# A quarter of the first modulation on TensorE, and a third pass whose transposes go through the spatial banks

## The chip, the cores and the metric

The program runs on all 8 NeuronCores of one Trainium2 chip, each with its own requests and no exchange between them. Each core has TensorE (PE, with its weight loads shown as PEld), VectorE (DVE), ScalarE (ACT), GpSimd (POOL) and the issuing engine SyncE (SP); the last two and ACT start DMA transfers. The metric is the device time of the slowest core in microseconds (us). Matrix results land in PSUM, here four tiles A, B, C and D of two 2-KB banks each (half a tile: D0 and D1); DVE and ACT read them from there.

## The reference, cut to what matters

Two layers over 4096 latent rows and 1024 context rows per core, 1024 channels wide:

```
per layer l: shift, scale, gate = split(silu(cond) @ w_ada[l] + b_ada[l], 3)
             h = rmsnorm(x) * (1 + scale) + shift
             x = x + gate * rmsnorm(mixer_l(h))
layer 0:     mixer = [latent attention * silu(gate_a) | pooling * silu(gate_b)] @ w_out
layer 1:     u, v, g = split(h @ w_in, 3);  u = gelu(u);  v = layernorm(gelu(v))
             mixer = (u * spatial(v) * silu(g)) @ w_out     (spatial: a 128x128 mix of positions, 4 groups)
```

cond has two rows per core: its own latent condition and the one shared by the context.

## The kernel before, in words

The rows are taken in 10 blocks of 512 (8 latent, 2 context), four tiles of 128 rows each. The order on every engine is written out by hand; engines meet through semaphores, each engine runs its own list in order, and SP issues nearly all loads and stores in the order of its list.

**Set-up (0 to about 90 us).** SP loads 16 tiles `adas` of 128 output channels of `w_ada[0]` (512 KB each) through 8 slots. For each, `gemv_one` (line 1399) on DVE multiplies it with the two condition rows, which PE has spread over all partitions, and sums along the row: 32 DVE instructions for shift and scale of layer 0. Meanwhile ACT squares the first four row tiles `X`, POOL takes the roots and DVE scales them (line 1353). POOL issues the loads of `W_in`, first 448 columns, then 1024 more (lines 1885, 1889), behind waits on the DVE's progress. When the latter have landed, SP issues the inputs of two weight foldings, `piT` (2 MB) last, and the second of them (line 804) ends the set-up.

**First pass (to 394 us).** Per block: transposes, projections, gates, pooling input, queries and keys; POOL sums the pooling windows (`pool_sums`), DVE finishes them in `mix_b` (lines 1387, 1390).

**Attention (to 1125 us).** Rounds of two steps; a step is 128 queries' scores against 256 keys (line 836), the rotary part (846), exp on ACT, and values (902). Side work takes a place in the rotation of A, B, C: at the end of a unit DVE normalises, PE transposes (863), DVE copies (1538), PE multiplies by the value weights (872), DVE gates (1551). `mix_b(NB - 1)`, the pooling of the last block, stands in DVE's list one round after the first unit's end. SP's list has the context queries' loads (line 572) behind the store of that block, and the first loads of the third pass six rounds before the last.

**Third pass (to the end).** Per block b: `v_rows` (4 products, line 1012) and, mixed in, `out_one` of block b+1 (4, line 959), `gate_c` (4, line 986), `spatial` (8 small products through D0 and D1, line 1028), `turn_x1` of block b+1 (32 transposes, line 975), `u_first` and `u_next` of block b+1 (4, lines 996 and 986), `out_two` (4, line 1040). A product here is 16 matmuls of 128x512. `u_first` waits within its loop for each pair of the eight slices of `h2` that DVE (`even_fill2`, 1656) and ACT (`odd_fill2`) make from the transposes. The products take A, B, C in turn through `group()`, which waits until the reader of three products earlier has freed the tile. DVE's list holds `x1_rows` (1636, 1640), `x1_norm` (1647, into `TB3`, from which the transposes read), the layer norm of v (1666 to 1677), `gate_sg` and `gate_u` (1685, 1694), `mix_c` (1702, 1708) and `y_scale` (1718, 1721). POOL makes all inverse roots from sums by ACT's squares.

Of the kernel before, what the change touches and what calls it, by code (L numbers as in the profile page):

```python
# [8 lines left out]
F32 = mybir.dt.float32  # L9
# [20 lines left out]
def build_program():  # L30
# [16 lines left out]
    w_adaT = din("w_adaT", [2, 24, 128, D])  # L47
    b_adaT = din("b_adaT", [128, 2, 24])
# [49 lines left out]
    with ExitStack() as es:  # L98
# [78 lines left out]
        crow1 = at(su_crow, "crow1", [1, 2, D], F32)  # L177
        piT = at(su_pit, "piT", [128, 4, D], F32)
# [146 lines left out]
        s_sb = sem("o_turned")  # L325
        s_sbe = sem("o_turned_copied")
# [140 lines left out]
        fill_order = [(bank_o, t) for t in range(8)] + [(bank_t, i) for i in range(2)] + [(bank_u, i) for i in range(4)]  # L467
        for b in range(NB):
# [8 lines left out]
            if more:  # L477
                fill_order += [(bank_t, 2 * b + 2 + i) for i in range(2)]
                fill_order += [(bank_u, 4 * b + 4 + i) for i in range(4)]
            fill_order += [(bank_w, 4 * b + t) for t in range(4)]  # L480
        for k, (tab, n) in enumerate(fill_order):
            tab[n] = k % 3

        def sync_program(sp):
# [5 lines left out]
            for a in range(16):  # L490
                if a >= 8:
                    sp.wait_ge(s_ada, a - 7)
                sp.dma_start(out=adas[a % 8][:], in_=w_adaT[0, 8 * (a % 2) + a // 2]).then_inc(s_as[a % 8], 16)
                if a == 4:
                    load_x(0)
                    load_x(1)
                if a == 5:
                    load_x(2)
                if a == 6:
                    load_x(3)  # L500
                if a == 7:
# [8 lines left out]
                    sp.dma_start(out=identF[:], in_=ident_d).then_inc(s_cst, 16)  # L510
# [90 lines left out]
            for n in range(NR + 6):  # L601
# [28 lines left out]
                if n == NR - 6:  # L630
# [43 lines left out]
        def tensor_program(pe):  # L674
# [8 lines left out]
            for j in range(2):  # L683
# [4 lines left out]
                freed[GN[j]] = (s_ada, 16)  # L688
# [275 lines left out]
            def turn_x1(b):  # L964
                for i in range(2):
                    g = group()
                    assert g == bank_t[2 * b + i]
                    if i == 0:
                        pe.wait_ge(s_tb3, 4 * b + 4)
                    for half in range(2):  # L970
                        f = 2 * i + half
                        for cc in range(2):
                            for t in range(4):
                                o0 = half * 1024 + cc * 512 + t * 128
                                ins = pe.transpose(GRPT[g][:, o0:o0 + 128],
                                                   TB3[:, t, (2 * f + cc) * 128:(2 * f + cc + 1) * 128], ident[:])
                        ins.then_inc(s_t3, 1)
                    freed[GN[g]] = (s_h3v, 2 * b + i + 1)
                    freed[GN[g] + "a"] = (s_h3a, 2 * b + i + 1)
# [52 lines left out]

            def out_two(b, t):
                g = group()
                n = 4 * b + t
                if t == 0:
                    pe.wait_ge(s_mt, 8 * b + 8)
# [16 lines left out]
            turn_x1(0)  # L1054
# [5 lines left out]
            for b in range(NB):  # L1060
# [19 lines left out]
                spatial(b, 4)  # L1080
                if more:
                    u_next(b + 1, 1)
                spatial(b, 5)
                if more:
                    u_next(b + 1, 2)
                spatial(b, 6)
                spatial(b, 7)
                if more:
                    u_next(b + 1, 3)
                for t in range(4):  # L1090
                    out_two(b, t)

        def scalar_program(act):
# [7 lines left out]
            act.wait_ge(s_cond, 16)  # L1101
            go(crow1[:], crow1[:], AF.Silu).then_inc(s_csilu, 1)

# [36 lines left out]
            for t in range(4):  # L1140
                square_x(0, t)
            even_fill(0, 1)
# [96 lines left out]
            def odd_fill2(b, f):  # L1239
                j = cj(b)  # L1240
                act.wait_ge(s_t3, 4 * b + f + 1)
                src = GRPT[bank_t[2 * b + f // 2]]
# [51 lines left out]
            for b in range(NB):  # L1294
# [12 lines left out]
                if rows:  # L1307
                    x1_square(m + 1)
                    out_square(m + 2)
# [15 lines left out]
        def vector_program(v):  # L1325
# [68 lines left out]
            def gemv_one(a, j):  # L1394
                if j == 0:
                    hold()
                elif a >= 1:
                    v.wait_ge(s_ada, a)
                ins = v.scalar_tensor_tensor(out=junk1[j][:], in0=adas[a % 8][:], scalar=1.0, in1=AB[j][:], op0=ALU.mult,
                                             op1=ALU.mult, accum_out=modc[:, 0, 8 * (a % 2) + a // 2, j:j + 1])  # L1400
# [9 lines left out]
            for a in range(16):  # L1410
                if a >= 3:
                    v.wait_ge(s_as[a % 8], 16 * (a // 8 + 1))
                    gemv_one(a, 0)
                gemv_one(a, 1)
                if 10 <= a < 14:
                    norm_x(0, a - 10)
            v.wait_ge(s_cst, 128)
            v.wait_ge(s_ada, 16)
# [642 lines left out]
```

## Time and profile before

| | |
|---|---|
| times shown | 2026.07 us median of 3 (1964.19 to 2113.96) |
| the profiled execution | 1943.21 us, span of its slowest core 1941.6 us |
| the eight cores in it | 1935.4 to 1941.6 us, mean granted clock 0.981 to 0.983 |
| busy in the span | PE 1814.8 us (93%), DVE 929.9 (48%), ACT 1021.8 (53%), POOL 361.0 (19%) |
| the chain that ended last | PE 72%, DVE 9%, issue 6%, POOL 6%, DMA 3%, ACT 2% |

A busy PE is a sum of pipelined matmuls whose ends are modelled, so two neighbours can overlap by a fraction of a microsecond; the distance from start to start is the time that one takes in a row of equals. In a timeline row the brackets give the idle time of the engine before it and what ended that.

### The profile page before, as it was taken

To read this page: it belongs to the slowest core of one execution; us is meant where nothing else is said; L and a number is where in the kernel's file an instruction comes from. 1 tells how busy PE (TensorE), PEld (TensorE's weight loads), DVE (VectorE), ACT (ScalarE), POOL (GpSimd) and SP (SyncE) were. 2 spreads that over 40 slices of the span, in tenths; PEclk is the share of its full clock that TensorE was granted. 3 is DMA by queue.
4 is the path that set the end of the run, shared out by engine and by line. 5 is a ranking of instruction groups with operands and counts; after the bars stand their busy time and mean duration, and the time that the engine had idled before them with its cause. 6 is when DMAs were issued, how large, how long until landed. Compare 5 with 4: busy or idle time off the path is not lost.

```text
span 1941.6 us, 36061 instructions; the slowest of 8 cores (1935.4 to 1941.6 us)
## 1 busy us (share of the span) xinstructions
PE 1814.8 (93%) x12721; PEld 922.4 (48%) x12721; DVE 929.9 (48%) x1388; ACT 1021.8 (53%) x1350; POOL 361.0 (19%) x570
## 2 busy tenths in 40 slices
PE   1899999979999999999999989999999999999996
PEld 0544545435555555555555544444444444444442
DVE  7256666532333333211111145566675676766756
ACT  1465556467777777777777743333343333333421
POOL 1134545350000000000000021213122131231210
PEclk9999999999999999999999999999999999999997
DMA  9845443227654344110100050203112032030211
GB/s 254 205 143 140 143 144 120 86 65 185 143 112 104 75 107 116 55 36 13 39 10 7 10 157 1 87 23 109 54 56 87 22 109 87 23 104 18 75 44 44
DMA packets 62001, 165.60 MB, mean 85 GB/s; under 512 B 8706, under 2 KB 26114, under 8 KB 61570
## 3 DMA queue, kind: packets, MB, share of 16 engines
q1 hardware_dynamic: 56546, 149.41, 25.2%
q0 software_dynamic: 5280, 13.90, 5.0%
q8 instruction: 107, 1.75, 0.4%
q14 instruction: 66, 0.54, 0.1%
q10 hardware_dynamic: 2, 0.01, 0.0%
HBM read 131.82 MB, written 45.36 MB: 91 GB/s over the span
## 4 chain that ended last, share of the span: by engine, by line
PE 72%; DVE 9%; issue 6%; POOL 6%; DMA 3%; ACT 2%; DVEq 0%; SPq 0%; POOLq 0%; ACTq 0%
PE ps_D L902 13%; PE ps_B L732 5%; PE ps_A L732 5%; PE ps_C L836 4%; PE ps_A L836 4%; PE ps_B L836 4%; POOL sb_rt L1798 3%; PE ps_D L722 3%; PE ps_A L1040 3%; PE ps_C L846 3%; PE ps_A L846 2%; PE ps_B L846 2%; PE ps_B L1040 2%; PE ps_C L1040 2%; DVE sb_sg L1685 2%
## 5 line engine op out<-in xcount | busy, mean ns | idle before, releaser
L902 PE MATMUL ps_D<-sb_KR,sb_P 128*128 128x129 bf16 x4416 | 302.8, 220 | 0.3 <-ACT sb_P L1096 0.3
L902 PEld LDWEIGHTS ps_D<-sb_KR,sb_P 128*128 128x128 bf16 x4416 | 260.9, 97 | 79.8 <-issue 74.5
L1096 ACT ACTIVATE sb_P<-ps_C 128x1024 bf16<-128x1024 f32 x187 | 190.9, 1021 | 65.4 <-PE ps_C L846 61.2
L1096 ACT ACTIVATE sb_P<-ps_A 128x1024 bf16<-128x1024 f32 x185 | 188.9, 1021 | 66.8 <-PE ps_A L846 65.7
L1096 ACT ACTIVATE sb_P<-ps_B 128x1024 bf16<-128x1024 f32 x180 | 183.7, 1021 | 57.9 <-PE ps_B L846 55.8
L1796 POOL TENSOR_SCALAR sb_rt<-sb_ms 128x1 f32<-128x1 f32 x120 | 48.7, 406 | 886.3 <-ACT sb_sq L1097 765.2
L836 PE MATMUL ps_C<-sb_QA,sb_KT 128*128 128x512 bf16 x374 | 111.5, 380 | 8.5 <-DVE sb_onT L1538 7.4
L836 PE MATMUL ps_A<-sb_QA,sb_KT 128*128 128x512 bf16 x370 | 109.9, 378 | 4.0 <-ACT sb_P L1096 1.8
L1798 POOL TENSOR_TENSOR sb_rt<-sb_rt,sb_mhalf 128x1 f32<-128x1 f32 x160 | 108.5, 678 | 23.7
L732 PE MATMUL ps_A<-sb_hT,sb_W_in 128*128 128x512 bf16 x480 | 108.5, 379 | 0.5 <-ACT sb_W_in L1096 0.5
L836 PE MATMUL ps_B<-sb_QA,sb_KT 128*128 128x512 bf16 x360 | 106.9, 378 | 2.0 <-DVE sb_R L1595 1.1
L732 PE MATMUL ps_B<-sb_hT,sb_W_in 128*128 128x512 bf16 x480 | 108.5, 379 | 0.0
L1526 DVE RECIPROCAL sb_rcp<-ps_D 128x4 f32<-128x4 f32 x40 | 7.3, 183 | 204.2 <-PE ps_D L902 204.2
L986 PE MATMUL ps_C<-sb_h,sb_Wi 128*128 128x512 bf16 x384 | 86.8, 379 | 1.0 <-DVE sb_tmp L1636 0.9
L986 PE MATMUL ps_A<-sb_h,sb_Wi 128*128 128x512 bf16 x368 | 83.2, 379 | 0.3
L1702 DVE SCALAR_TENSOR_TENSOR sb_svt<-ps_D,sb_lngc,sb_R 128x512 f32<-128x512 f32 x80 | 59.7, 746 | 49.4 <-PE ps_D L1028 49.4
L986 PE MATMUL ps_B<-sb_h,sb_Wi 128*128 128x512 bf16 x368 | 83.2, 379 | 0.2
L1097 ACT ACTIVATE sb_sq3x<-sb_Y 128x1024 bf16<-128x1024 f32 x40 | 42.3, 1057 | 74.8 <-DVE sb_Y L1640 74.7
L732 PEld LDWEIGHTS ps_B<-sb_hT,sb_W_in 128*128 128x128 bf16 x480 | 47.0, 98 | 56.6
L732 PEld LDWEIGHTS ps_A<-sb_hT,sb_W_in 128*128 128x128 bf16 x480 | 46.6, 98 | 54.4 <-issue 0.6
L846 PE MATMUL ps_C<-sb_QP,sb_KP 64*128 64x512 bf16 x374 | 72.3, 383 | 0.0
L846 PE MATMUL ps_A<-sb_QP,sb_KP 64*128 64x512 bf16 x370 | 71.4, 383 | 0.0
(240 smaller groups left out, 3018.2 us busy)
## 6 DMA issues: line engine op xcount, KB each, us to landing
sb_X<-xs SPq DMA_DIRECT2D x32, 512.0 KB, 9.3
sb_adar<-w_adaT SPq DMA_DIRECT2D x32, 512.0 KB, 6.4
sb_Y<-xs SPq DMA_DIRECT2D x32, 512.0 KB, 5.2
ys<-sb_Y SPq DMA_DIRECT2D x32, 512.0 KB, 3.1
sb_adas<-w_adaT SPq DMA_DIRECT2D x16, 512.0 KB, 12.0
sb_Wi<-w_inc POOLq DMA_DIRECT2D x8, 768.0 KB, 9.7
sg_d<-sb_sgA SPq DMA_DIRECT2D x10, 512.0 KB, 5.1
qa_d<-sb_qab SPq DMA_DIRECT2D x10, 512.0 KB, 3.1
```

What stands on the lines that cost most here:

```text
L722: ins = pe.matmul(Db[:, o0:o0 + 448], hT[b % 2][:, k, t * 128:(t + 1) * 128], W_in[:, k, 0:448], start=(k == 0), stop=(k == 7))
L732: ins = pe.matmul(bank[:, cc * 512:(cc + 1) * 512], W_in[:, k, w0_:w0_ + 128], hT[b % 2][:, k, :], start=(k == 0), stop=(k == 7))
L836: pe.matmul(S[:, half * 512:(half + 1) * 512], KT[:, 2 * d["pair"] + half, :], qa, start=True, stop=False)
L846: ins = pe.matmul(S[:, half * 512:(half + 1) * 512], KP[half * 64:(half + 1) * 64, d["pair"], :], QP[d["qs"]][half * 64:(half + 1) * 64, h ...
L902: ins = pe.matmul(DbO[:, c // 2, c % 2, 0:129], pb[:, half * 512 + c * 128:half * 512 + (c + 1) * 128], KR[:, 2 * d["pair"] + half, 0:129] ...
L986: ins = pe.matmul(GRP[g][:, cc * 512:(cc + 1) * 512], Wi[:, k, w0_:w0_ + 128], h2[:, k, :], start=(k == 0), stop=(k == 7))
L1040: ins = pe.matmul(GRP[g][:, nb * 512:(nb + 1) * 512], us[:, k, t * 128:(t + 1) * 128], Wc[:, k, nb * 512:(nb + 1) * 512], start=(k == 0), ...
L1096: return act.activation(out=out, in_=in_, func=func, scale=scale, bias=bias)
L1097: return act.activation(out=out, in_=in_, func=func, scale=scale, accum_out=accum)
L1702: v.scalar_tensor_tensor(out=svt[j % 2][:].rearrange("p (t n) -> p t n", t=4), in0=Db[:, (j % 2) * 512:(j % 2) * 512 + 512].rearrange("p ( ...
L1796: link(g.tensor_scalar(out=out, in0=in_, scalar1=EPS, scalar2=None, op0=ALU.add))
L1798: g.tensor_tensor(out=out, in0=out, in1=mhalf[:, 0:width], op=ALU.pow).then_inc(done, 1)
```

## The change

In the set-up, 4 of the 16 `adas` tiles (the last four of scale) are replaced by four loads of the same 512 KB in another layout (`w_adaC`), and PE makes the products: eight float32 matmuls into D0, an ACT copy, four transposes into D1, a second ACT copy into `modc`. DVE's share falls from 32 to 24 instructions. The other 12 tiles pass through slots 0 to 3 and then 4 to 7; the last four of them, and what SP issues after them, wait for PE's product. The condition rows are loaded a second time by columns (`condc`) and both loads are awaited ahead of the first Silu. In attention `mix_b(NB - 1)` stands three rounds later in DVE's list, and the first loads of the third pass eight rounds earlier in SP's. In the third pass the transposes are split: the first 16 go to D0 and D1 ahead of the last gate product, the other 16 take one turn of A, B, C instead of two; every `spatial` but the last block's stands behind `u_first`; `mix_c` is split into `mix_in` and `mix_out`, run in pairs behind all `gate_u`; the first `out_two` runs over k outermost with a wait per k; some steps change places on ACT, DVE and POOL.

```diff
@@ SP, set-up
-            for a in range(16):
-                if a >= 8:
-                    sp.wait_ge(s_ada, a - 7)
-                sp.dma_start(out=adas[a % 8][:], in_=w_adaT[0, 8 * (a % 2) + a // 2]).then_inc(s_as[a % 8], 16)
-                if a == 4:
+            for a in range(12):
+                if 4 <= a < 8:
+                    sp.wait_ge(s_ada, a - 3)
+                if a == 8:
+                    sp.wait_ge(s_pg, 1)
+                slot = a % 4 if a < 8 else a - 4
+                sp.dma_start(out=adas[slot][:], in_=w_adaT[0, ADA_ORDER[a]]).then_inc(s_as[slot], 16)
+                if a == 3:
+                    sp.dma_start(out=identF[:], in_=ident_d).then_inc(s_id2, 16)
+                    for i in range(4):
+                        sp.dma_start(out=adas[4 + i][:].rearrange("p (k n) -> p k n", k=2), in_=w_adaC[i]
+                                     ).then_inc(s_as[4 + i], 16)
                     load_x(0)
                     load_x(1)
+                if a == 4:
+                    load_x(2)
                 if a == 5:
-                    load_x(2)
-                if a == 6:
                     load_x(3)
...
             sp.wait_ge(s_wg, 64)
+            sp.wait_ge(s_pg, 2)
...
-                if n == NR - 6:
+                if n == NR - 14:
@@ PE, set-up
+            pe.wait_ge(s_csilu, 2)
+            for k in range(8):
+                if k % 2 == 0:
+                    pe.wait_ge(s_as[4 + k // 2], 16)
+                ins = pe.matmul(Db[0:2, 0:512], csl[:, k, :], adas[4 + k // 2][:, (k % 2) * 512:(k % 2) * 512 + 512],
+                                start=(k == 0), stop=(k == 7))
+            ins.then_inc(s_pg, 1)
+            pe.wait_ge(s_pgc, 1)
+            pe.wait_ge(s_id2, 16)
+            for c in range(4):
+                ins = pe.matmul(Db[:, 512 + 2 * c:514 + 2 * c], grow[:, c * 128:(c + 1) * 128], identF[0:2, 0:2],
+                                start=True, stop=True)
+            ins.then_inc(s_pg, 1)
@@ PE, third pass
+            def turn_first(b):
+                take("D0")
+                take("D1")
+                pe.wait_ge(s_tb3, 4 * b + 4)
+                turn_two(b, 0, DbT)
...
+            def turn_second(b):
+                g = group()
+                turn_two(b, 2, GRPT[g])
...
+            def out_two_first(b):
+                g = group()
+                for k in range(8):
+                    pe.wait_ge(s_mt, 8 * b + k + 1)
+                    for nb in range(2):
+                        ins = pe.matmul(GRP[g][:, nb * 512:(nb + 1) * 512], us[:, k, 0:128],
+                                        Wc[:, k, nb * 512:(nb + 1) * 512], start=(k == 0), stop=(k == 7))
...
-                gate_c(b, 0)
-                gate_c(b, 1)
-                spatial(b, 0)
-                gate_c(b, 2)
-                spatial(b, 1)
+                for i in range(3):
+                    gate_c(b, i)
+                    if not more and i >= 1:
+                        spatial(b, 2 * i - 2)
+                        spatial(b, 2 * i - 1)
+                if more:
+                    turn_first(b + 1)
                 gate_c(b, 3)
-                spatial(b, 2)
                 if more:
-                    turn_x1(b + 1)
-                spatial(b, 3)
-                if more:
+                    turn_second(b + 1)
                     u_first(b + 1)
-                spatial(b, 4)
...
-                for t in range(4):
+                    for i in range(1, 4):
+                        spatial(b, 2 * i - 2)
+                        spatial(b, 2 * i - 1)
+                        u_next(b + 1, i)
+                    spatial(b, 6)
+                    spatial(b, 7)
+                else:
+                    for j in range(4, 8):
+                        spatial(b, j)
+                out_two_first(b)
+                for t in range(1, 4):
                     out_two(b, t)
@@ ACT, set-up and third pass
+            act.dma_start(out=csl[:], in_=condc).then_inc(s_cond, 16)
+            act.wait_ge(s_cond, 32)
             go(crow1[:], crow1[:], AF.Silu).then_inc(s_csilu, 1)
+            go(csl[:], csl[:], AF.Silu).then_inc(s_csilu, 1)
...
+            act.wait_ge(s_pg, 1)
+            go(grow[:], Db[0:2, 0:512], AF.Identity).then_inc(s_pgc, 1)
+            act.wait_ge(s_pg, 2)
+            go(modc[:, 0, 12:16, :].rearrange("p k j -> p (k j)"), Db[:, 512:520], AF.Identity).then_inc(s_pgc, 1)
...
@@ ACT, odd_fill2 (DVE's even_fill2 likewise, for f == 0)
                 act.wait_ge(s_t3, 4 * b + f + 1)
+                if b >= 1 and f == 1:
+                    act.wait_ge(s_gg, 4 * b)
...
+                    out_square(m + 2)
                     x1_square(m + 1)
-                    out_square(m + 2)
...
-                for i in range(1, 4):
+                for i in range(1, 3):
                     gate_tanh(b, i)
                 if more:
                     odd_fill2(b + 1, 1)
+                gate_tanh(b, 3)
+                if more:
                     odd_fill2(b + 1, 3)
@@ DVE
-                if r == first_end + 1:
+                if r == first_end + 4:
                     mix_b(NB - 1)
...
                     x1_norm(b + 1, 0)
+                    x1_rows(b + 1, 2)
                 v_norm(b, 3)
                 if rows:
+                    x1_rows(b + 1, 3)
                     x1_norm(b + 1, 1)
-                    x1_rows(b + 1, 2)
-                    x1_rows(b + 1, 3)
                     x1_norm(b + 1, 2)
...
-                mix_c(b, 0)
+                if not more:
+                    mix_pair(b, 0)
                 gate_sg(b, 2)
                 gate_u(b, 2)
-                mix_c(b, 1)
                 if more:
                     even_fill2(b + 1, 0)
+                    even_fill2(b + 1, 2)
+                else:
+                    mix_pair(b, 2)
                 gate_sg(b, 3)
-                if more:
-                    even_fill2(b + 1, 2)
                 gate_u(b, 3)
-                for j in range(2, 8):
-                    mix_c(b, j)
+                for j in range(0 if more else 4, 8, 2):
+                    mix_pair(b, j)
@@ POOL
-            g.wait_ge(s_ada, 5)
+            g.wait_ge(s_ada, 4)
             g.dma_start(out=W_in[:, :, 0:448], in_=w_in_g[:, :, 0:448]).then_inc(s_wst, 16)
             root_x(0)
-            g.wait_ge(s_ada, 8)
+            g.wait_ge(s_ada, 6)
...
                     root_one(0, m + 1, s_wq3, s_wr)
-                    root_one(1, m + 1, s_x1q, s_x1r)
+                    root_one(0, m + 2, s_wq3, s_wr)
                 v_root(b, 3)
                 if rows:
-                    root_one(0, m + 2, s_wq3, s_wr)
+                    root_one(1, m + 1, s_x1q, s_x1r)
                     root_one(0, m + 3, s_wq3, s_wr)
```

## Rows read from the trace of the kernel before

**Rows 1.** The chain that ended last, in time: start us, us, what.

```profile
33.19 27.23 DMA sb_W_in<-w_in_g
63.21 16.40 DMA sb_piT<-w_piT
...
1165.59 5.30 PE ps_B L996 x16
...
1290.57 6.41 PE ps_B L996 x16
...
1844.89 5.30 PE ps_C L996 x16
```

**Rows 2.** Timeline of PE at one block boundary: start us, us, engine, line.

```profile
1507.56 3.62 PE L986 MATMUL ps_B<-sb_h,sb_Wi 128*128 128x512 bf16 x16
...
1518.62 3.62 PE L986 MATMUL ps_B<-sb_h,sb_Wi 128*128 128x512 bf16 x16
1522.07 0.39 PE L1028 MATMUL ps_D<-sb_W_sT,sb_vh 128*128 128x128 bf16 x4
1522.30 1.06 PE L975 MATMUL ps_C<-sb_ident,sb_TB 128*128 128x128 bf16 x16
1524.05 1.05 PE L975 MATMUL ps_A<-sb_ident,sb_TB 128*128 128x128 bf16 x16 [0.70 <-DVE sb_sg L1685]
...
1528.58 5.17 PE L996 MATMUL ps_B<-sb_h,sb_Wi 128*128 128x512 bf16 x16 [2.63 <-DVE sb_sg L1685]
```

**Rows 3.** Busy time per window: engines, then PEclk, DMA share, GB/s.

```profile
20.00:30.00 10.00, 0.00 (x0) 0.00 (x0) 10.00 (x19) 2.30 (x4) 2.21 (x3) 1.00 0.83 256
45.00:60.00 15.00, 8.56 (x53) 5.64 (x54) 10.08 (x21) 3.69 (x8) 0.00 (x0) 1.00 1.08 159
...
445.00:1125.00 680.00, 675.14 (x6552) 370.60 (x6549) 164.46 (x341) 506.88 (x521) 8.59 (x16) 1.00 0.31 72
...
1448.00:1452.00 4.00, 2.27 (x6) 0.88 (x7) 3.83 (x7) 0.00 (x0) 0.00 (x0) 0.73 0.02 4
```

**Rows 4.** Timeline of DVE, then of ACT, at the boundary of Rows 2.

```profile
1508.15 0.81 DVE L1677 TENSOR_SCALAR sb_vh<-sb_vg,sb_bag,sb_rt 128x1024 bf16<-128x1024 f32 x1 [1.95 <-POOL sb_rt L1798]
...
1518.50 0.75 DVE L1647 TENSOR_SCALAR sb_TB<-sb_Y,sb_rt 128x1024 bf16<-128x1024 f32 x1
...
1526.21 0.99 DVE L1656 TENSOR_SCALAR sb_h<-ps_C,sb_Gc,sb_modc 128x512 bf16<-128x512 bf16 x2
...
1522.39 1.02 ACT L1096 ACTIVATE sb_th<-ps_B 128x1024 f32<-128x1024 f32 x1 [2.65 <-PE ps_B L986]
1523.45 1.45 ACT L1096 ACTIVATE sb_h<-ps_C,sb_modc,sb_Gc 128x512 bf16<-128x512 bf16 x2
```

**Rows 5.** Timeline of PE at the first block boundary.

```profile
1213.05 3.61 PE L996 MATMUL ps_A<-sb_h,sb_Wi 128*128 128x512 bf16 x16 [1.49 <-DVE sb_sg L1685]
```

**Rows 6.** Timeline of PE, then of DVE, in the last block.

```profile
1916.07 5.98 PE L1040 MATMUL ps_A<-sb_Wc,sb_us 128*128 128x512 bf16 x16 [3.33 <-DVE sb_us L1708]
...
1915.23 0.69 DVE L1708 TENSOR_TENSOR sb_us<-sb_svt,sb_us 128x512 bf16<-128x512 f32 x1 [0.17 <-DVE sb_svt L1702]
```

**Rows 7.** Start of attention: PE, DVE, SP timelines; landing of two QP loads.

```profile
432.81 1.01 PE L836 MATMUL ps_C<-sb_QA,sb_KT 128*128 128x512 bf16 x2 [7.39 <-DVE sb_onT L1538]
...
436.70 0.59 PE L836 MATMUL ps_A<-sb_QA,sb_KT 128*128 128x512 bf16 x2
...
447.98 0.59 PE L836 MATMUL ps_C<-sb_QA,sb_KT 128*128 128x512 bf16 x2
...
436.32 1.79 SPq L572 DMA_DIRECT2D sb_QP<-qp_d  x4
...
DMA to landing us min/median/max: 4.5/5.4/6.4
```

**Rows 8.** Timeline of PE at the end of attention.

```profile
1127.64 3.61 PE L959 MATMUL ps_A<-sb_Wo,sb_MX 128*128 128x512 bf16 x16 [2.24 <-DMA sb_MX<-ma_d]
```

**Rows 9.** Timeline of DVE in the set-up: one weight product.

```profile
50.11 1.21 DVE L1399 SCALAR_TENSOR_TENSOR sb_junk<-sb_adas,ps_B 128x1024 bf16<-128x1024 f32 x1
```

More of the change, by code:

```diff
@@ L47, in build_program @@
     w_adaT = din("w_adaT", [2, 24, 128, D])
+    w_adaC = din("w_adaC", [4, 128, 2, 512])
+    condc = din("condc", [128, 8, 2])
     b_adaT = din("b_adaT", [128, 2, 24])
@@ L325, in build_program @@
         s_sb = sem("o_turned")
+        s_id2 = sem("ident_f32")
+        s_pg = sem("ada_rows_product")
+        s_pgc = sem("ada_rows_copied")
         s_sbe = sem("o_turned_copied")
@@ L466, in build_program @@
         bank_o, bank_u, bank_v, bank_g, bank_w, bank_t = {}, {}, {}, {}, {}, {}
-        fill_order = [(bank_o, t) for t in range(8)] + [(bank_t, i) for i in range(2)] + [(bank_u, i) for i in range(4)]
+        fill_order = [(bank_o, t) for t in range(8)] + [(bank_t, 0)] + [(bank_u, i) for i in range(4)]
         for b in range(NB):
@@ L477, in build_program @@
             if more:
-                fill_order += [(bank_t, 2 * b + 2 + i) for i in range(2)]
+                fill_order.append((bank_t, b + 1))
                 fill_order += [(bank_u, 4 * b + 4 + i) for i in range(4)]
@@ L482, in build_program @@
             tab[n] = k % 3
+        ADA_ORDER = (0, 8, 1, 9, 2, 10, 3, 11, 4, 5, 6, 7)
         def sync_program(sp):
@@ L962, in out_one, with turn_two @@
                 freed[GN[g]] = (s_wf, n + 1)
[L964 to L972, printed above, removed]
-                            for t in range(4):
[L974 to L979, printed above, removed]
+            def turn_two(b, f0, dst):
+                for half in range(2):
+                    f = f0 + half
+                    for cc in range(2):
+                        for t in range(4):
+                            o0 = half * 1024 + cc * 512 + t * 128
+                            ins = pe.transpose(dst[:, o0:o0 + 128],
+                                               TB3[:, t, (2 * f + cc) * 128:(2 * f + cc + 1) * 128], ident[:])
+                    ins.then_inc(s_t3, 1)
+            def turn_first(b):
[3 more added lines that the diff above has]
+                turn_two(b, 0, DbT)
+                freed["D0"] = (s_h3v, 2 * b + 1)
+                freed["D1"] = (s_h3a, 2 * b + 1)
+            def turn_second(b):
+                g = group()
+                assert g == bank_t[b]
+                turn_two(b, 2, GRPT[g])
+                freed[GN[g]] = (s_h3v, 2 * b + 2)
+                freed[GN[g] + "a"] = (s_h3a, 2 * b + 2)
             def wide(c0, i, b):
@@ L1053, in tensor_program @@
                 out_one(1, t)
-            turn_x1(0)
+            turn_first(0)
+            turn_second(0)
             pe.wait_ge(s_wi, 128)
@@ L1398, in gemv_one @@
                     v.wait_ge(s_ada, a)
-                ins = v.scalar_tensor_tensor(out=junk1[j][:], in0=adas[a % 8][:], scalar=1.0, in1=AB[j][:], op0=ALU.mult,
-                                             op1=ALU.mult, accum_out=modc[:, 0, 8 * (a % 2) + a // 2, j:j + 1])
+                slot = a % 4 if a < 8 else a - 4
+                ins = v.scalar_tensor_tensor(out=junk1[j][:], in0=adas[slot][:], scalar=1.0, in1=AB[j][:], op0=ALU.mult,
+                                             op1=ALU.mult, accum_out=modc[:, 0, ADA_ORDER[a], j:j + 1])
                 if j == 0:
@@ L1409, in vector_program @@
             v.wait_ge(s_fq, 2)
-            for a in range(16):
+            for a in range(12):
                 if a >= 3:
-                    v.wait_ge(s_as[a % 8], 16 * (a // 8 + 1))
+                    v.wait_ge(s_as[a % 4 if a < 8 else a - 4], 16 if a < 4 else 32)
                     gemv_one(a, 0)
                 gemv_one(a, 1)
[L1415 to L1418, printed above, removed]
+                if 7 <= a < 11:
+                    norm_x(0, a - 7)
+            v.wait_ge(s_cst, 112)
+            v.wait_ge(s_ada, 12)
+            v.wait_ge(s_pgc, 2)
+            v.wait_ge(s_id2, 16)
             for j in range(2):
@@ L1652, in even_fill2 @@
                 v.wait_ge(s_t3, 4 * b + f + 1)
-                src = GRPT[bank_t[2 * b + f // 2]]
+                if b >= 1 and f == 0:
+                    v.wait_ge(s_gg, 4 * b)
+                src = DbT if f < 2 else GRPT[bank_t[b]]
                 for cc in range(2):
@@ L1708, in mix_c, with mix_pair @@
                 v.tensor_tensor(out=us[:, j, :], in0=svt[j % 2][:], in1=us[:, j, :], op=ALU.mult).then_inc(s_mt, 1)
+            def mix_pair(b, j):
+                mix_in(b, j)
+                mix_in(b, j + 1)
+                mix_out(b, j)
+                mix_out(b, j + 1)
             def y_scale(b, t):
```

32 lines of the change are left out of this document (14 added, 18 removed).

## The prediction

> **What bounds the kernel now.** I read the chain that ended last first, then PE's timeline at a block boundary of the third pass, then the windows. The chain [rows 1] shows two things. In the set-up its long pieces are transfers: the wide part of `W_in` lands at 33.19 + 27.23 = 60.4 us, `piT` at 63.21 + 16.40 = 79.6, and only then can the last folding start. In the third pass it is PE's product groups, and among them one that is too long: `u_first`, 16 matmuls in 5.30 to 6.41 us, eight times from 1290.57 to 1844.89, seven periods of 554.32 / 7 = 79.19 us.
>
> PE's timeline says why [rows 2]. An ordinary product takes 3.45 from start to start (1518.62 to 1522.07), `spatial` 0.23 (1522.07 to 1522.30), 16 transposes up to 1.06. After the last gate product of a block PE has only transposes and `spatial` to do: it waits 0.70 and 2.63 us for `gate_sg` on DVE, which must free a tile of A, B, C, and then `u_first` takes 5.17 instead of 3.45. In that stretch the granted clock is 0.73 on average [rows 3], that is 1.2 GHz in about half of it. Work of one period: 20 x 3.45 + 8 x 0.23 + 2 x 1.06 = 73.0. So 79.2 - 73.0 = 6.2 us per boundary are idle or slow. The reader is to see that the expensive stage is this boundary, not the average PE, which is busy throughout.
>
> **The eight later boundaries.** Nothing is taken from PE's work; its order changes. The first 16 transposes need D0 and D1, free since the last `mix` of the block before, and stand ahead of the last gate product, so no `gate_sg` is waited for. They do need the last `x1_norm`. That one started at 1518.50 [rows 4], and the third gate product ended at 1518.62 - 0.23 = 1518.39 [rows 2]; without the two `spatial` in between and with the second gate product no longer late, the new place is at 1507.56 + 3 x 3.45 = 1517.9. In DVE's new list `x1_rows` of tile 2 fills the 1.95 us in which DVE waited ahead of `v_norm` [rows 4], and POOL's and ACT's lists are turned to match, so I put the last `x1_norm` about 1.95 earlier, ending near 1517.2: no wait, with 0.7 to spare. If all of it failed the wait would be 1518.50 + 0.75 - 1517.9 = 1.3.
>
> From the end of the last gate product, E: the new wait on `s_gg` lets DVE and ACT write `h2` only now. Behind it queue, on DVE, the other fill, the last `gate_sg`/`gate_u` and all `mix`; on ACT, the last tanh, a fill and `u_gelu`. DVE's first two slices take 0.99 [rows 4]; PE covers 1.06 with the other transposes; `u_first` starts about E + 1.2. ACT needs 1.45 + 1.02 + 1.45 [rows 4], so slices 6 and 7 are there at E + 4.1, while the 12 matmuls before them (2.6 us) end at E + 3.8. I charge 0.5 us of waits. Behind `u_first` the `spatial` pairs go between products of 3.45, in which DVE has time for a pair of `mix`. `out_two`'s first product runs over k, so the last pair is covered by its first 12 matmuls; the price of the wait per k has no row, nearest is `u_first`, which does the same: nothing to 1.7 us; I take nothing, as 3.61 was seen there too [rows 5]. Sum: 79.2 - 73.5 = 5.7 us, 8 times: **45.6** (bounds 4.0 to 6.2 each).
>
> **First boundary and prologue.** There PE waited 1.49 and `u_first` ran at 3.61 [rows 5]; of that I take 1.2. The prologue's `u_first`, 5.30 at 1165.59 [rows 1], also waited for a tile and now does not, but its slices come from the same DVE chain: 1.0 (0 to 1.8). Together **2.2**.
>
> **Last block.** `out_two` started at 1916.07 after 3.33 idle and took 5.98, because `mix` is a chain on DVE with 0.17 us of waiting in each [rows 6]. Pairs remove 8 x 0.17 = 1.4, so the last `mix` ends near 1914.5 instead of 1915.9, and 12 of the 16 matmuls no longer stand behind it. If they are all slow, they end about 1916, against 1922.0: **6.1** (1.4 to 7).
>
> **Start of attention.** PE stood 7.39 us for a copy that DVE had behind `mix_b` [rows 7]. `mix_b` itself waits for POOL and keeps its time; three rounds later in the list it delays `o_gate` instead, which frees a tile that PE wants one round later. PE resumes at about 433.1, not with the scores it did at 432.81 but with those of 436.70: 3.6 us. A stall of nearly 3 us is left, nearest to the 2.63 that cost clock, so 1.5 of it may be lost again: **2.1** (1 to 3.6). What is late next are the context queries: their loads queue on SP behind the store of that block, the last goes out by 438.11 and landed at most 6.4 later, 444.5; PE then wants them at 447.98 - 3.6 = 444.4. They become the next bound, at no cost yet.
>
> **End of attention.** PE waited 2.24 us for the loads of the third pass [rows 8]. Issued eight rounds earlier they are there, and the chain behind moves up as a whole: **2.2** (1.5 to 2.3). On SP nothing queues behind their waits, which are long fulfilled by then.
>
> **Set-up.** DVE loses 8 products of about 1.2 us [rows 9], 9.7 us. But the same bytes are loaded. DMA was full at 45 to 60 us (share 1.08) and had room only at 20 to 30 us (0.83, [rows 3]): 10 x (1.08 - 0.83) = 2.5 us at most come forward. DVE will wait for tiles instead, since eight loads now come ahead of them, `X` included; POOL's `root_x` follows later, and the wide `W_in` behind it in POOL's queue. SP's wait for PE's product holds four tiles and all that follows, but the queue is full meanwhile. I take **1.5** (-2 to 2.5). PE's float32 products and the two ACT copies run while both engines have nothing to do; what they cost uncovered is bounded by zero and by the 9.7 that they replace. The second condition load delays Silu and DVE's start by zero to 6.4 (QP, [rows 7]), which DVE's gain covers.
>
> The Trainium skill ("DMA: Bandwidth & Descriptors", Where 436 GB/s comes from) puts a core's HBM limit at about 358 GB/s. By it the loads would not be the bound, the 9.7 us of DVE would come through and the time would be that of rival 3. The trace does not agree: 256 and 159 GB/s with the engines busy [rows 3], and the rows decide.
>
> **Sum.** 45.6 + 2.2 + 6.1 + 2.1 + 2.2 + 1.5 = 59.7. The profiled execution took 1943.21 (span 1941.6): 1943.2 - 59.7 = **1884 us**. It is 83 us below the median shown (2026.07) and 21 below the lowest (1964.19); the sum stands against the profiled one.
>
> **Rivals.**
> 1. *The rows are late for the early transposes.* Place: `s_tb3` ahead of the last gate product, a chain of four engines whose order was changed. For: it had 1518.50 as its start. Against: the 1.95 of idle. Price 1.3 to 2.5 x 8 = 10 to 20: 1894 to 1904. Chance 0.16.
> 2. *DVE becomes the bound behind `u_first`.* All eight `mix`, the last `gate_sg` and `gate_u` now stand there. If they lag, `out_two` waits about 2 us at k = 6 and 7 and loses 1.7 of clock: 3.7 x 9 = 33, 1917. Against: three `u_next` of 3.45 cover them. Chance 0.12.
> 3. *Loads are not the bound.* If the transfers closed up, the set-up would gain the 9.7 instead of 1.5: 1876. Against: rows 1. Chance 0.06.
> 4. *Slower.* From `u_first` to the last `u_next` PE now meets waits for slices and for D0, D1 strung along. If these hold the granted clock at 1.2 GHz, four products cost 13.8 us more per block, 9 blocks 124 us: 2008. It decides from 59.7 / 9 = 6.6 us of half clock per block. Against: 1.00 over 680 us of attention with its many small waits, and 3.61 after 1.49 idle [rows 3, 5]. Chance 0.04.
>
> **Numbers.** Forecast 0.62. About 2% (39 us, below 1904) is what a measurement can tell. Faster: 0.62 + 0.14 of rival 1 + 0.06 = 0.82; within 2%: 0.02 + 0.12 = 0.14; slower 0.04. The range reaches from rival 3 with larger boundaries, 1868, to rival 1 at its worst with the 21 us by which the lowest time shown exceeds the profile, 1904 + 21 = 1925; left out are 2 and 4, and the tails.
>
> **What would show it.** Right: `u_first` starts 73 to 74 us apart, takes 3.5 to 4 at clock 1.00, and PE's wait ahead of it is below 0.5. Rival 1: a bracket before the first transposes naming `TB3`. Rival 2: brackets inside `out_two`. Attention: a stall of 2 to 3 us near 430, no wait for MX. Set-up: folding still starts when `piT` lands, at 77 to 80 us. The prediction is wrong if the period stays above 77.

## The result

The changed kernel took **1895.81 us** (median of 4 runs, 1893.75 to 1898.18) beside 1961.08 for the fastest run of the kernel before: ratio of the runs **0.966 [0.9636, 0.9684]**, faster. Some executions of the kernel before have one die at a lower clock and are left out; even so its times move more from run to run than those of the changed kernel (1943.21 in its profiled execution), so a comparison stage by stage has to be made between two profiled executions: 1893.75 against 1943.21, spans 1892.2 (core 5) against 1941.6 (core 3). That is 49.4 us gained, where the prediction's sum said 59.7: 10.3 are missing. The ratio of 0.966 flatters the change. In the experiments below, the kernel before took 1942 to 1948 us, and against 1946.68, the median of the first of them, the ratio is 0.974.

The span falls into stages at marks that both traces have. Columns: before, after, difference, forecast.

| stage (from, to) | before | after | diff | forecast |
|---|---|---|---|---|
| set-up and first pass: start, first attention score | 394.88 | 402.74 | **+7.86** | -1.5 |
| attention: first score, first `out_one` | 732.76 | 730.87 | **-1.89** | -4.3 |
| first `out_one`, `out_two` of block 0 | 100.11 | 97.32 | -2.79 | -2.2 |
| `out_two` of block 0, of the last block but one | 633.54 | 587.04 | -46.50 | -45.6 |
| from there to the last block's second `out_two` | 60.60 | 54.48 | -6.12 | -6.1 |
| to the end | 19.71 | 19.75 | +0.04 | 0 |

The chain of waits of the changed kernel (start, length, what) says where to look. Three transfers that were not in it before are in it now: the columns of the condition, a tile of weights, and the context queries. In the third pass PE's groups come at even distances:

```profile
1.57 7.76 DMA sb_csl<-condc
34.97 25.00 DMA sb_adas<-w_adaT
...
445.31 9.06 DMA sb_QP<-qp_d
...
1288.88 3.71 PE ps_B L1036 x16
1362.16 3.71 PE ps_B L1036 x16
...
1802.27 3.71 PE ps_B L1036 x16
...
1867.18 5.43 PE ps_C L1078 x16
```

PE's timeline at a block boundary (start, duration, line, operation, in brackets the idle time ahead of it and what ended it), which answers to [rows 2]; the window of PE, DVE, ACT, POOL and clock stands under it:

```profile
1352.92 3.62 PE L1026 MATMUL ps_B<-sb_h,sb_Wi 128*128 128x512 bf16 x16
1356.40 1.05 PE L1002 MATMUL ps_D<-sb_ident,sb_TB 128*128 128x128 bf16 x16
1357.29 3.62 PE L1026 MATMUL ps_C<-sb_h,sb_Wi 128*128 128x512 bf16 x16
1360.74 1.06 PE L1002 MATMUL ps_A<-sb_ident,sb_TB 128*128 128x128 bf16 x16
1362.16 3.71 PE L1036 MATMUL ps_B<-sb_h,sb_Wi 128*128 128x512 bf16 x16 [0.36 <-DVE sb_h L1719]
1365.71 0.61 PE L1068 MATMUL ps_D<-sb_W_sT,sb_vh 128*128 128x128 bf16 x8
...
1350.00:1368.00 18.00, 17.64 (x112) 8.94 (x110) 15.17 (x20) 8.61 (x11) 1.35 (x3) 1.00 0.03 10
```

The waits of 0.70 and 2.63 us are gone, 0.36 is left, `u_first` (now L1036) takes 3.71 at a granted clock of 1.00. Its starts from 1288.88 to 1802.27 are 513.39 / 7 = 73.34 us apart, before 79.19.

The set-up shows the loss. DVE's products (L1458), then SP's and POOL's loads (the DMA_DIRECT2D rows are issues), PE's folding and the DMA engines in two stretches (the columns of [rows 3]):

```profile
16.69 1.22 DVE L1458 SCALAR_TENSOR_TENSOR sb_junk<-sb_adas,ps_A 128x1024 bf16<-128x1024 f32 x1 [16.69 <-PE ps_A L701]
30.92 1.22 DVE L1458 SCALAR_TENSOR_TENSOR sb_junk<-sb_adas,ps_A 128x1024 bf16<-128x1024 f32 x1 [1.96 <-DMA sb_adas<-w_adaT]
50.51 1.22 DVE L1458 SCALAR_TENSOR_TENSOR sb_junk<-sb_adas,ps_A 128x1024 bf16<-128x1024 f32 x1 [9.96 <-DMA sb_adas<-w_adaT]
62.75 0.26 DVE L1481 TENSOR_TENSOR sb_modc<-sb_modc,sb_badac 128x16 f32<-128x16 f32 x2 [0.24 <-DVE sb_junk L1458]
...
31.58 4.05 SPq L505 DMA_DIRECT2D sb_adas<-w_adaT  x4
35.30 2.94 POOL L1962 DMA_DIRECT2D sb_W_in<-w_in_g  x4
...
89.18 1.95 PE L836 MATMUL ps_D<-sb_poolw,sb_piT 128*128 128x128 f32 x16
...
20.00:25.00 5.00, 5.00 (x7) 0.73 (x6) 4.79 (x9) 2.30 (x4) 0.00 (x0) 1.00 0.42 143
45.00:50.00 5.00, 0.00 (x0) 0.00 (x0) 0.00 (x0) 0.00 (x0) 0.00 (x0) 0.50 1.08 247
```

DVE starts 5.4 us later than before (16.69 against 11.30), has eight products less, and still ends at 62.5 instead of 51.3, because it waits 1.96, 1.74 and 9.96 us for tiles. The last four tiles are issued at 31.6 to 35.6, next to the wide loads of `W_in` (35.30), and land at 50.4 to 60.0. The folding starts at 89.18, not 79.84, and no longer waits for `piT`, which landed at 80.7, about as before (79.6). The row of the kernel before shows what the prediction passed over:

```profile
79.84 9.37 PE L804 MATMUL ps_D<-sb_poolw,sb_piT 128*128 128x128 f32 x64 [1.95 <-DMA sb_piT<-w_piT]
```

PE reached the folding at 77.9, only 1.95 us ahead of `piT`. Ahead of the folding its list holds transposes and products of block 0, which need DVE's modulation. From DVE's last product to PE's arrival it is 26.6 us before and 26.7 after, so DVE's 11.2 us, less the 1.95, come through.

In attention the stall has changed its place. PE's rows:

```profile
440.92 0.59 PE L868 MATMUL ps_C<-sb_QA,sb_KT 128*128 128x512 bf16 x2 [0.99 <-DVE sb_mixA L1612]
...
454.61 1.01 PE L868 MATMUL ps_C<-sb_QA,sb_KT 128*128 128x512 bf16 x2 [4.80 <-DMA sb_QP<-qp_d]
...
1133.61 3.62 PE L991 MATMUL ps_A<-sb_Wo,sb_MX 128*128 128x512 bf16 x16
```

The 7.39 us of [rows 7] are 0.99, but 14 us later PE waits 4.80 for the context queries (QP). At the end the product of the third pass follows at once: the 2.24 of [rows 8] are gone.

### The profile page after: what moved, and what is told of

Read it like the earlier page. It is cut to its first block, busy times and chain, and to the rows that moved or that the text cites. A ratio compares the mean times of both kernels' runs of the same rounds, so it can differ in the third digit from the quotient of the medians.

```text
span 1892.2 us, 36184 instructions; the slowest of 8 cores (1881.9 to 1892.2 us)
## 1 busy us (share of the span) xinstructions
PE 1805.4 (95%) x12745; PEld 919.9 (49%) x12745; DVE 916.0 (48%) x1372; ACT 1021.6 (54%) x1353; POOL 353.9 (19%) x570
## 4 chain that ended last, share of the span: by engine, by line
PE 87%; DVE 4%; issue 2%; DMA 2%; POOL 2%; ACT 1%; SPq 0%; DVEq 0%; POOLq 0%; ACTq 0%
PE ps_D L934 13%; PE ps_B L764 5%; PE ps_A L764 5%; PE ps_C L1026 5%; PE ps_C L868 4%; PE ps_A L868 4%; PE ps_B L868 4%; PE ps_A L1052 3%; PE ps_D L754 3%; PE ps_B L991 3%; PE ps_B L1026 3%; PE ps_A L1026 3%; PE ps_C L878 3%; PE ps_A L878 2%; PE ps_B L878 2%
## 5 line engine op out<-in xcount | busy, mean ns | idle before, releaser
L1869 POOL TENSOR_SCALAR sb_rt<-sb_ms 128x1 f32<-128x1 f32 x120 | 50.4, 420 | 835.9 <-ACT sb_sq L1145 759.4
L1026 PE MATMUL ps_C<-sb_h,sb_Wi 128*128 128x512 bf16 x464 | 104.9, 379 | 0.0
L1871 POOL TENSOR_TENSOR sb_rt<-sb_rt,sb_mhalf 128x1 f32<-128x1 f32 x160 | 100.3, 627 | 23.7
L1026 PE MATMUL ps_B<-sb_h,sb_Wi 128*128 128x512 bf16 x336 | 75.9, 379 | 0.0
L1145 ACT ACTIVATE sb_sq<-ps_C 128x1024 bf16<-128x1024 f32 x30 | 30.7, 1023 | 80.3 <-PE ps_C L1078 36.6
L764 PEld LDWEIGHTS ps_A<-sb_hT,sb_W_in 128*128 128x128 bf16 x480 | 46.5, 98 | 54.4 <-issue 0.6
L1026 PE MATMUL ps_A<-sb_h,sb_Wi 128*128 128x512 bf16 x320 | 72.3, 379 | 0.0
```

What stands on the lines that cost most here:

```text
L764: ins = pe.matmul(bank[:, cc * 512:(cc + 1) * 512], W_in[:, k, w0_:w0_ + 128], hT[b % 2][:, k, :], start=(k == 0), stop=(k == 7))
L1026: ins = pe.matmul(GRP[g][:, cc * 512:(cc + 1) * 512], Wi[:, k, w0_:w0_ + 128], h2[:, k, :], start=(k == 0), stop=(k == 7))
L1869: link(g.tensor_scalar(out=out, in0=in_, scalar1=EPS, scalar2=None, op0=ALU.add))
L1871: g.tensor_tensor(out=out, in0=out, in1=mhalf[:, 0:width], op=ALU.pow).then_inc(done, 1)
```

## Experiments

Marks of all eight cores (mean, range), since the kernel's time is that of the slowest: end of DVE's first-modulation products, first attention score, and the length of attention up to the third pass's first product.

| kernel | DVE ends | first score | attention | time, ratio to before |
|---|---|---|---|---|
| before | 51.3 (50.4-52.2) | 393.7 (391.9-395.4) | 732.0 (730.5-733.4) | 1943.21 profiled |
| after | 62.2 (59.4-65.3) | 402.3 (399.2-405.3) | 727.1 (724.8-730.9) | 1895.81, 0.966 |
| setup_undone | 52.0 (50.9-54.0) | 394.4 (390.8-398.2) | 727.7 (724.0-732.6) | 0.9703 [0.9666, 0.9741] |
| setup_alone | 63.4 (60.5-65.5) | 403.6 (400.4-405.6) | 732.0 (730.7-736.0) | 1.004 [1.0018, 1.0061] |
| cond_apart | 60.9 (57.1-64.9) | 401.6 (397.1-405.5) | 726.3 (724.7-730.0) | 1894.87, 0.9738 [0.9719, 0.9757] |
| context_loads_first | 63.8 (61.3-66.9) | 403.9 (401.1-406.9) | 725.3 (724.0-727.4) | 1893.08, 0.9727 [0.9708, 0.9747] |
| wide_later | 55.8 (54.4-57.5) | 397.3 (394.8-401.4) | 726.9 (724.4-729.7) | 1891.12, 0.9717 [0.9698, 0.9736] |
| consts_later | 49.8 (49.3-50.3) | 401.0 (399.5-401.9) | 725.7 (724.8-727.7) | 1891.66, 0.9719 [0.97, 0.9738] |
| setup_undone_ctx_first | 51.1 (50.3-52.3) | 392.2 (390.5-394.3) | 724.3 (724.0-725.6) | **1881.09, 0.9675** [0.965, 0.9699] |
| mended | 51.5 (49.8-53.1) | 392.5 (390.3-395.3) | 724.5 (723.1-725.8) | **1881.71, 0.9676** [0.9659, 0.9693] |
| attention_undone | 51.3 (50.4-52.2) | 393.5 (390.4-396.9) | 731.8 (730.2-733.4) | one run, 1890.22 |
| fewer_bytes | 45.5 (43.4-46.8) | 387.8 (383.8-390.7) | 724.7 (723.7-726.1) | 1875.74, 0.9654 [0.9626, 0.9682] |

The ratio of `after` is against 1961.08 and 1964.19, those of the other rows against 1942 to 1948, so it is not to be compared with them.

### Which part lost: setup_undone and setup_alone

The first takes the change's set-up out of the changed kernel, the second puts it alone into the kernel before.

> The changed kernel with the first modulation computed as before the change (16 tiles by DVE, no column load of the condition, the old order of loads); the rest of the change stays. Theory A (the set-up is what ate the gain: DVE starts 5.4 us later and then waits 14 us for tiles): the first score starts again at 392 to 395 us instead of 402.7, the time falls by 8 to 9, to about 1887. Rival B (the later first score is chance, cores of one run lie 6 us apart): the first score stays near 400 and the time near 1896. Rival C (a later set-up is given back later): first score at 394, time near 1896 all the same.

> The kernel before with only the set-up part of the change (a quarter of the first modulation on TensorE, its loads and waits); attention and third pass as before. Theory A: slower than before by 8, the first score at 402 to 403, everything behind it shifted as a whole. Rival B: no difference, within 2 us. The forecast on record said 1.5 faster.

Theory A holds both ways: the first score goes back by 7.9 us on the mean and comes 9.9 later with the set-up alone, which is slower by 0.4% (about 8 us). It is no chance of single cores. In setup_undone three cores now wait 3.8 to 6.5 us for the context queries, so the whole gain does not come through (rival C, for some cores).

### Why DVE ends late: cond_apart, wide_later, consts_later

```
cond_apart:    csl's load on a semaphore of its own; rows' Silu waits s_cond >= 16, not 32
wide_later:    cond_apart, and   g.wait_ge(s_ada, 6) -> 9   ahead of W_in's wide loads
consts_later:  cond_apart, and   if a == 7: (constants)  ->  if a == 11:
```

> The changed kernel, where the column form of the condition has a semaphore of its own, so that Silu of the rows waits for its own load alone. Theory A1 (the second condition load costs 5.4 of the loss, since DVE's start sets when slots come free): rows' Silu at 5.3, DVE's first product at 11.3, its last one 4 to 6 earlier than 62.4, the time 1890 to 1892. Rival A2 (the tiles' loads set DVE's end, whenever it starts): DVE starts at 11.3 but ends at 61 to 62 after longer waits, the time within 1.5 of 1896.

A2: DVE started at 10.7, as meant, and ended 1.3 us earlier on the mean. My first explanation, the second condition load, is nearly worthless; on the slowest core the 5.4 came back as a longer wait:

```profile
10.62 1.22 DVE L1459 SCALAR_TENSOR_TENSOR sb_junk<-sb_adas,ps_A 128x1024 bf16<-128x1024 f32 x1 [10.62 <-PE ps_A L701]
53.12 1.22 DVE L1459 SCALAR_TENSOR_TENSOR sb_junk<-sb_adas,ps_A 128x1024 bf16<-128x1024 f32 x1 [14.31 <-DMA sb_adas<-w_adaT]
20.00:25.00 5.00, 2.93 (x7) 0.42 (x5) 1.52 (x3) 2.30 (x4) 0.92 (x1) 1.00 1.00 339
```

The last row, a window as in [rows 3] (PE, PEld, DVE, ACT, POOL, clock, DMA share, GB/s), settles one more thing. The stretch in which the DMA engines had run empty in the changed kernel (0.42) is full here, and DVE still ends at 60.9 on the mean. So the gap in the queue is not what cost the time.

> cond_apart, and POOL issues the four wide loads of W_in only after DVE's ninth tile instead of its sixth. Theory F (W_in's transfers of the software queue take the DMA engines from the last four tiles): those tiles land by 46, DVE's last product ends at 48 to 52 instead of 57 to 65, the first score comes at 392 to 396 (mean of the cores of cond_apart 401.6), the time 1885 to 1889. Rival G (the tiles land late because SP issues them late): DVE ends at 57 or later, the time within 2 of cond_apart. Rival F2 (W_in then comes too late for the gates and the folding): DVE ends by 52, the first score at 400 all the same.

> cond_apart, and SP issues the seven loads of constants behind the last four tiles instead of ahead of them. Theory G (late issue on SP): the last four tiles are issued 3 to 5 us earlier, at 22 to 24, and DVE's last product ends as much earlier, at 54 to 60, time 1889 to 1892. Theory F (W_in's transfers take the engines): DVE ends less than 2 earlier, the time within 2 of cond_apart.

Neither theory holds alone. With `W_in` later DVE ends 5.1 earlier, with the tiles issued ahead of the constants 11.1 earlier. But then the constants are what is late. Rows of DVE and PE of consts_later and, as the last, one of its loads (KB each, us from issue to landing); under them the chain of wide_later:

```profile
48.11 1.20 DVE L1459 SCALAR_TENSOR_TENSOR sb_junk<-sb_adas,ps_B 128x1024 bf16<-128x1024 f32 x1
61.30 0.26 DVE L1482 TENSOR_TENSOR sb_modc<-sb_modc,sb_badac 128x16 f32<-128x16 f32 x2 [11.97 <-DMA sb_ef<-efac]
63.15 1.86 PE L741 MATMUL ps_C<-sb_ident,sb_TB 128*128 128x128 bf16 x16 [14.10 <-DVE sb_hT L1425]
sb_lngc<-lng_c SPq DMA_DIRECT2D x1, 4.0 KB, 22.9
```

```profile
1.06 1.96 DMA sb_crow<-cond
...
28.93 16.87 DMA sb_adas<-w_adaT
...
49.90 16.45 DMA sb_W_in<-w_in_g
...
70.65 15.52 DMA sb_piT<-w_piT
```

In consts_later DVE has its products at 49.3 and waits 11.97 for the last constant. Two things hold the constants there. SP's loads landed in the order of its list: the last tile, issued at 25.8, at 44.7, then the constants, issued at 26.4 to 34.9, at 45.8 to 61.0. And `W_in`'s wide loads, issued at 33.0 to 35.2, passed beside them and landed at 48.6 to 61.8. In the kernel before, the same constants were issued at 9.5 to 18.1 and landed at 24.0 to 27.0. What is issued just ahead of, beside or behind the wide loads lands at 46 to 62, be it a tile of 512 KB or 4 KB of constants (22.9 us). In wide_later `W_in` itself is late, and after it `piT`. The Trainium skill ("DMA: Bandwidth & Descriptors", Issuing engines are not separate DMA queues) says that transfers of all issuing engines run on the same 16 DMA engines and interleave; these rows agree.

### Putting it right: context_loads_first, setup_undone_ctx_first, mended

```
context_loads_first:  store_mix_b(NB - 2); ...; wait s_pl >= NB; load_q(NBL, 2, 1); store_mix_b(NB - 1)
setup_undone_ctx_first:  setup_undone + context_loads_first
mended:  cond_apart + context_loads_first, the seven constants issued behind load_x(1), ahead of tile 5
```

> The changed kernel, where SP issues the loads of the context queries once POOL's last sums are done, ahead of the store of the last block's half mix instead of behind it. Theory D (the wait of 4.80 us for these loads is what ate the gain at the start of attention): that wait is gone, from the first score to the first product of the third pass 727 us instead of 730.9, the time about 1892. Rival E (the next wait takes its place, a copy of DVE behind the last half mix or a bank): the stretch shrinks by less than 1.5.

D: no core waits for the context queries, attention is 724.0 to 727.4 on all cores instead of 724.8 to 730.9.

> The changed kernel with both losses undone: the first modulation as before the change, and the context queries' loads ahead of the store of the last half mix. If the two losses are what was found and add up: first score at 394, 725 us to the first product of the third pass, no wait for QP, 1880 to 1884. If another wait takes the place of the loads when the set-up is earlier: 1886 to 1890.

> The whole change, with three things put right: the column form of the condition has its own semaphore (cond_apart), the seven loads of constants stand ahead of the fifth tile, where SP waits anyway, and the context queries' loads ahead of the store of the last half mix (context_loads_first). Theory (one pool of transfers: what stands behind W_in's wide loads lands near 60, so tiles and constants must be ahead of them; then W_in and piT bound the set-up as before): DVE's last product ends at 48 to 52, the first score at 392 to 396, so no better than before the change; 724 to 726 us of attention, time 1879 to 1884, level with setup_undone_ctx_first. Rival (with DVE early the set-up gains what the change meant it to): first score at 385 to 389, time 1872 to 1877. Rival (constants ahead delay the tiles): first score at 399 or later.

Both beat both kernels and are level. In `mended` all tiles and constants are ahead of `W_in`'s wide loads, DVE has 24 products instead of 32, and the set-up is as long as with the old one: 392.5 against 392.2. DVE only waits more. Its waits in the slowest core:

```profile
27.64 1.22 DVE L1459 SCALAR_TENSOR_TENSOR sb_junk<-sb_adas,ps_A 128x1024 bf16<-128x1024 f32 x1 [7.42 <-DMA sb_adas<-w_adaT]
31.46 1.22 DVE L1459 SCALAR_TENSOR_TENSOR sb_junk<-sb_adas,ps_A 128x1024 bf16<-128x1024 f32 x1 [1.45 <-DMA sb_adas<-w_adaT]
36.60 1.22 DVE L1459 SCALAR_TENSOR_TENSOR sb_junk<-sb_adas,ps_A 128x1024 bf16<-128x1024 f32 x1 [2.77 <-DMA sb_adas<-w_adaT]
```

### Are bytes the bound: fewer_bytes

> mended, where only the first of the four tiles for TensorE's quarter of the modulation is loaded and used four times (so that quarter of the first modulation is not computed from its own weights): 1.5 MB fewer pass in the set-up, all instructions of the engines stay. Theory (bytes: the loads bound the set-up, and the change left them as they were): DVE's waits of some 11 us shrink by 1.5 MB at about 300 GB/s, 5 us, its last product ends at 46 to 47 instead of 49.8 to 53.1, and the folding and the first score follow by 3 to 6, to 387 to 390 (mean of mended 392.5). Rival (DVE's own 24 products and its start bound the set-up): DVE ends within 1.5 of mended and the first score at 391 to 394.

DVE ends 6.0 us earlier and the first score comes 4.7 earlier for 1.5 MB less, with every instruction of the engines kept; left out are three of the four tiles for TensorE. On the slowest core `W_in` lands at 55.1 (61.2 in `mended`) and `piT` at 74.0 (79.8). The loads bound the set-up, and the change moved none of them away.

### Which edit of attention and of the third pass is worth what

> setup_undone_ctx_first with the last half mix back at the first round after its place before the change, and the third pass's loads back at six rounds before the end. Theory: a stall of 5 to 7.4 us near 432 for a copy behind the half mix, and 2.24 us for MX at the end; from the first score to the first product of the third pass 724.1 + 3.6 + 2.2 = 730 us. Rival (the stall at the start only moves, the context loads being early now): 726 to 727.

The old places cost 731.8 - 724.3 = 7.5 us on the mean, more than the 4.3 forecast. Most of it is the start of attention, since the wait for MX is only 0.6 on the mean of the cores. The stall ahead of the scores is 7.38 again, the wait for MX 1.01 in the slowest core:

```profile
434.77 1.01 PE L839 MATMUL ps_C<-sb_QA,sb_KT 128*128 128x512 bf16 x2 [7.38 <-DVE sb_onT L1561]
...
1129.71 3.61 PE L962 MATMUL ps_A<-sb_Wo,sb_MX 128*128 128x512 bf16 x15 [1.01 <-DMA sb_MX<-ma_d]
```

```
banks_undone:    turn_first in a tile of A, B, C, behind gate_c(b, 3), in place of D0 and D1 ahead of it
k_order_undone:  out_two_first:  pe.wait_ge(s_mt, 8 * b + k + 1)  ->  8 * b + 8
```

> The changed kernel where the first half of a block's transposes takes a tile of A, B, C again and stands behind the last gate product; spatial products stay behind u_first, out_two's first product over k stays. Theory (the wait for a tile that gate_sg must free is what made the boundary long): u_first waits 2 to 3.5 us for gate_sg and takes 5 instead of 3.7, the period goes from 73.4 back to 77.5 to 79, the time to 1928 to 1940. Rival (moving the spatial products behind u_first alone gives most of it): period at most 75, time below 1910.

> The changed kernel, where out_two's first product keeps its order over k but waits for the block's last mix ahead of its first matmul. Theory (the order over k hides the last products behind the mix in the last block alone): in the last block the product starts at the last mix's end, some 3.2 us later than before this edit, and ends 1.2 to 3.5 later; the eight blocks before keep their 73.4. Rival (the block boundaries need it too): the period grows by 0.3 or more, 2.4 us and more over eight.

They took 1928.71 and 1934.93 us. Both gave a period near 77 (core 5 of banks_undone 617.05 / 8 = 77.1; the mean of k_order_undone 619.5 / 8 = 77.4), against 73.4: each edit alone leaves a wait at every boundary. For k_order_undone the rival was right: the order over k is needed in every block. The two prices do not add up: 3.7 and 4.0 us per block, where the whole change gave 5.8. Three rows of banks_undone, then two of k_order_undone:

```profile
1528.44 3.61 PE L1036 MATMUL ps_B<-sb_h,sb_Wi 128*128 128x512 bf16 x16 [3.27 <-DVE sb_sg L1747]
1682.27 3.61 PE L1036 MATMUL ps_A<-sb_h,sb_Wi 128*128 128x512 bf16 x16 [3.27 <-DVE sb_sg L1747]
1758.35 5.30 PE L1036 MATMUL ps_B<-sb_h,sb_Wi 128*128 128x512 bf16 x16 [3.27 <-DVE sb_sg L1747]
```

```profile
1391.84 3.61 PE L1078 MATMUL ps_C<-sb_Wc,sb_us 128*128 128x512 bf16 x16 [2.71 <-DVE sb_us L1774]
1467.96 5.30 PE L1078 MATMUL ps_C<-sb_Wc,sb_us 128*128 128x512 bf16 x16 [2.71 <-DVE sb_us L1774]
```

In the last block the changed kernel's DVE ends the last mix at 1870.17, 52.2 us behind the mark of the stage table (before 54.6): the pairs are worth some 2.4 of the 6.1, the order over k the rest. k_order_undone bears this out: there the last stretch to the second `out_two` takes 57.6 to 59.9 us on the eight cores, against 53.5 to 54.5.

## Why the prediction was right and wrong

**Right, with their sizes:** the eight boundaries (46.5 for 45.6; period 73.38 for 73.5; wait 0.36 for under 0.5; `u_first` 3.71 for 3.5 to 4) and the MX wait. The prologue and the first boundary are right in their sum (2.8 for 2.2), though the prologue's `u_first` still waits, 3.24 us, now for its slices. The place of the transposes and the order over k were both needed, as the steps said. Rivals 1, 2 and 4 did not occur: at the eight boundaries of the slowest core PE waits for `TB3` twice, 0.22 and 0.24 us, never ahead of `out_two`, and the clock is 1.00 in the one shown. Rival 3 did not either: fewer_bytes shows the loads to be the bound. By the figure that the prediction cited from the Trainium skill ("DMA: Bandwidth & Descriptors", Where 436 GB/s comes from: 358 GB/s) they would not have been. With the DMA engines full, 159 GB/s moved before [rows 3] and 247 after (45 to 50 us).

**Right in part by luck: the last block, 6.1 for 6.1.** The pairs gave 2.4 instead of 1.4. The product ended 2.4 behind the last mix instead of 1.5, which gave 3.7 instead of 4.6. The two misses cancel.

**Wrong: the set-up, +7.9 for -1.5.** The premise was right, the same bytes are loaded, and fewer_bytes shows it. The step that failed is the path: "folding still starts when `piT` lands". `piT` landed as before, but PE came 8.5 us behind it, since DVE's modulation ended 11.2 us later and that path had a slack of 1.95. The waits for tiles that delayed DVE were seen coming ("DVE will wait for tiles instead") and priced at nothing beyond what DVE gained; they measured 14.2 us in all on the slowest core. Two more sentences failed with it. "SP's wait for PE's product holds four tiles and all that follows, but the queue is full meanwhile": it was not, the DMA share fell to 0.42 at 20 to 25 us. But cond_apart filled that stretch and gained 1.3 us. What cost was the order: the last four tiles came out behind the constants and beside `W_in`'s wide loads and landed at 50.4 to 60.0, before at 38.6 to 45.8. "The second condition load delays Silu and DVE's start by zero to 6.4 ..., which DVE's gain covers": DVE did start 5.4 later, but this was neither covered nor the cause. The order is shown by edits: with `W_in` later, the constants later, or the constants early, DVE ends 5 to 11 us earlier than in cond_apart (wide_later, consts_later, `mended`). Whether the ring of four slots instead of eight has a part in it was not tried. The bounds, -2 to 2.5, came from how much could be pulled forward; how far a held tile falls behind was not in them. The nearest row stood in the trace, `W_in`'s 27.23 us to land [rows 1].

**Wrong: the start of attention, about 0 of 2.1 on the slowest core.** The stall shrank to 0.99, not to nearly 3: PE wanted the context queries 454.61 - 4.80 - 402.74 = 47.1 us behind the first score, where 53.1 less 3.6 was forecast: it came 6.0 us earlier, not 3.6. The loads went out at the same distance as before (41.2 against 41.4) and took 9.06 instead of 6.4 to land. "At no cost yet" rested on two times within 0.1 us of each other (444.5 and 444.4), each of which could move by 2. The cores differ: two of eight waited for nothing, the slowest for 4.80, and on the mean of the cores attention gained 4.9.

The rest of the 10.3 missing: 9.4 from the set-up, 2.4 from attention, less 1.5 that the third pass gave beyond the forecast. (The 83 and 21 us named beside the prediction's sum are the distances of the profiled 1943.21 from the times shown, not those of the forecast.)

## What to carry to other kernels

Work taken off one engine is a gain only where that engine ends last; where a stage is bound by its bytes, ask first what the new order does to the queue of loads, and put small constants and everything with an early reader ahead of the big transfers. A full queue is not enough: what counts is which load lands last and who waits for it. Where two paths meet, write down the slack of the shorter one beside the bound; here it was 1.95 us, and every delay beyond it came through. When a stall is taken away, compare the moment at which the next consumer arrives with the landing of what it needs, with the spread of both; a margin near zero is a wait on some cores, and the slowest core is the result.

## What was not expected of the hardware

One and the same wait in one and the same place did not always cost the clock. In the slowest core of banks_undone PE waits 3.27 to 3.30 us ahead of `u_first` at each of the eight boundaries; at five the product then ran at the lower level (5.30), at three at the upper (3.61). In that of k_order_undone 2.71 us cost it in six of eight. A price per boundary is a mean of the two.

A load of 4 KB took 22.9 us to land, 16.5 of them until the tile ahead of it on SP's list had landed (28.2 to 44.7). One of 8 KB spread over 128 partitions took 7.76 at the very start, while the 8 KB of `crow` in one row, issued by the same engine half a microsecond earlier, took 1.96 (the first row of wide_later's chain). How much of that is the shape and how much the tiles under way beside it was not tried.
